# Dots that read the token rows from PSUM, attention on one bank pair, and a first group whose gathers start from one head

## The edit

Every dot reads the tokens' rows from `fB`, which nothing else uses in the groups any more. Attention's turned probabilities go to `fA`, where the scores also are, so the scores of a unit wait for the copy of the turned probabilities of the unit before (`probsT_sb`); scores, maximum and exponential are placed one step later. Gates, merging, projection and the second turned tile use `fA` and `mB` in place of `fA` and `fB`, two steps later. In the first group the queries are placed every 3 steps, not every 4; the expert numbers of head 0 are made alone and handed over with a semaphore of their own, the numbers of head 1 follow, then those of pairs; dots run from step 180 (56 of them, one per step) and the scaled rows from step 190, where they ran from steps 200 and 216. GpSimd gathers the first six `w_v` rows after the first six `w_u` rows.

```diff
 
 
 A0, A_PERIOD = 0, 5
-M0, M_PERIOD = 85, 6
-O0 = 133
-L0 = 149
-K0, K_PERIOD = 161, 4
-
-PS0 = 162
+M0, M_PERIOD = 87, 6
+O0 = 135
+L0 = 151
+K0, K_PERIOD = 163, 4
+
 HAND1 = SLOTS - AHEAD - LEAD
 HAND0 = STEPS - AHEAD - LEAD
 
...
 
 
 T0, T_PERIOD = K0 + 2 * K_PERIOD + 1, 2 * K_PERIOD
-FIRST_LISTS = [spread(T0 + T_PERIOD * h, 1, 3) for h in range(PH)]
-FIRST_IDS = [spread(T0 + T_PERIOD * (2 * q + 1) + 3, 1, 4) for q in range(PAIRS)]
-T_LISTS = FIRST_LISTS[0:2] + [spread(a, 2, 3) for a in (188, 198, 207, 224, 234, 243)]
-T_IDS = FIRST_IDS[0:1] + [spread(a, 2, 4) for a in (204, 230, 248)]
+K_FIRST = 3
+FIRST_LISTS = [spread(K0 + a, gap, 3) for a, gap in
+               ((8, 1), (14, 1), (25, 2), (33, 2), (45, 2), (53, 2), (66, 2), (73, 2))]
+FIRST_ALONE = spread(K0 + 11, 1, 4)
+FIRST_IDS = [spread(K0 + a, gap, 4) for a, gap in ((19, 1), (38, 1), (58, 2), (79, 2))]
+US0, VS0 = K0 + 17, K0 + 27
+T_LISTS = [spread(T0 + T_PERIOD * h, 1, 3) for h in range(2)] + [spread(a, 2, 3) for a in (188, 198, 207, 224, 234, 243)]
+T_IDS = [spread(T0 + T_PERIOD + 3, 1, 4)] + [spread(a, 2, 4) for a in (204, 230, 248)]
 R_LISTS = [spread(a, 3, 3) for a in (8, 26, 44, 62, 80, 98, 116, 132)]
 R_IDS = [spread(a, 2, 4) for a in (35, 71, 107, 141)]
-for lists, ids, due in ((FIRST_LISTS, FIRST_IDS, HAND0), (T_LISTS, T_IDS, HAND0), (R_LISTS, R_IDS, HAND1)):
+for lists, ids, due in ((FIRST_LISTS, FIRST_IDS, US0 + TOPK), (T_LISTS, T_IDS, HAND0), (R_LISTS, R_IDS, HAND1)):
     for q in range(PAIRS):
         assert lists[2 * q][2] < lists[2 * q + 1][0] and lists[2 * q + 1][2] < ids[q][0]
         assert ids[q][3] < due + PSLOTS * q and ids[q][3] < STEPS
         assert q == 0 or ids[q - 1][3] < ids[q][0]
 assert all(a[0] >= T0 + T_PERIOD * h for h, a in enumerate(T_LISTS)) and R_IDS[PAIRS - 1][3] < L0
+assert all(a[0] > K0 + 2 * K_FIRST * h + K_FIRST + 4 for h, a in enumerate(FIRST_LISTS))
+assert FIRST_LISTS[0][2] < FIRST_ALONE[0] and FIRST_ALONE[3] < US0 and US0 + BATCH + 1 < VS0 and VS0 + LEAD <= STEPS
 assert LEAD % BATCH == 0
 
 
...
         mB = ps("mB", 1024)
         m0, m1 = mB[:, 0:512], mB[:, 512:1024]
         turned_to = (mB, fA)
+        front_banks = (fA[:, 0:512], fA[:, 512:1024], m0, m1)
         banks = (fA[:, 0:512], fA[:, 512:1024], fB[:, 0:512], fB[:, 512:1024])
 
         cos_even, cos_odd = acc[:, 0:EVEN], acc[:, 512:512 + HALFK]
...
         qc_sb, s_ps, s_sb = (sem(n) for n in ("qc_sb", "s_ps", "s_sb"))
         gmax_done, gexp_done = sem("gmax_done"), sem("gexp_done")
 
-        handed, h1_handed = sem("handed"), sem("h1_handed")
+        first_handed, handed, h1_handed = sem("first_handed"), sem("handed"), sem("h1_handed")
         u_in = [sem(f"u_landed{i}") for i in range(NU)]
         v_in = [sem(f"v_landed{i}") for i in range(NV)]
         u_free, scaled, y_read = sem("u_free"), sem("scaled"), sem("y_read")
...
                 nc.gpsimd.tensor_copy(KT[64:96, h, :], KT[64:96, 0, :]).then_inc(kr_all, 1)
             def gather_u(g, i):
                 g, i = slot_of(g, i)
-                if i % PSLOTS == 0:
+                if g == 0 and i == 0:
+                    pool.wait_ge(first_handed, 1)
+                elif i % PSLOTS == 0 or g == 0 and i == TOPK:
                     pool.wait_ge(handed, g * TILES * PAIRS + i // PSLOTS + 1)
                 pool.wait_ge(u_free, g * STEPS + i + 1)
                 t, s = divmod(i, SLOTS)
...
                     if has_slot(g, m + LEAD, last):
                         gather_v(g, m + LEAD)
 
-            peer(-1, False)
+            for m in range(STEPS):
+                if 0 <= m - US0 < LEAD + AHEAD:
+                    gather_u(0, m - US0)
+                if m - US0 == NU - 1:
+                    for i in range(NV):
+                        gather_v(0, i)
+                if NV <= m - VS0 < LEAD:
+                    gather_v(0, m - VS0)
             for g in range(GROUPS - 1):
                 peer(g, False)
             peer(GROUPS - 1, True)
...
                         if h % 4 == 3:
                             pe.drain().then_inc(w_free, 1)
                             pe.drain().then_inc(w_free, 1)
-                    if m == a + 2:
+                    if m == a + 3:
                         if qt == 0:
                             pe.wait_ge(q_nope, g * H + h + 1)
                             pe.wait_ge(q_rope, g * H + h + 1)
                         if positive(g * TILES * H + u):
-                            pe.wait_ge(probs_sb, g * TILES * H + u)
+                            pe.wait_ge(probsT_sb, g * TILES * H + u)
                         if u == 0:
                             if positive(g * TILES):
                                 pe.wait_ge(h1T_sb, g * TILES)
...
                         last.then_inc(scores_ps, 1)
                     if m == a + 6:
                         pe.wait_ge(probs_sb, g * TILES * H + u + 1)
-                        if positive(g * TILES * H + u):
-                            pe.wait_ge(probsT_sb, g * TILES * H + u)
-                        if u == 0 and g > 0:
-                            pe.wait_ge(u_free, NU + (g - 1) * STEPS + LEAD + AHEAD)
                         for k in range(TT):
-                            last = tr(fB[:, tok(k)], probs[:, tok(k)])
+                            last = tr(fA[:, tok(k)], probs[:, tok(k)])
                         last.then_inc(probsT_ps, 1)
                     if m == a + 9:
                         pe.wait_ge(probsT_sb, g * TILES * H + u + 1)
...
 
                 for dc in range(KD):
                     a = M0 + M_PERIOD * dc
-                    gb, yb = banks[dc % 2], banks[2 + dc % 2]
+                    gb, yb = front_banks[dc % 2], front_banks[2 + dc % 2]
                     for j in range(2):
                         if m == a + 2 * j:
                             if dc == 0 and j == 0:
...
                         if dc == 0:
                             pe.wait_ge(yT_in, 16 * (g + 1))
                             pe.wait_ge(oT_sb, (g + 1) * TILES)
+                            if g > 0:
+                                pe.wait_ge(y_read, (g - 1) * TILES + 1)
                         if positive(g * KD + dc - 1):
                             pe.wait_ge(m_done, g * KD + dc - 1)
                         w = chunk(g, WM0 + 3 * dc + 2)
...
                         w = chunk(g, WO0 + k)
                         for t in range(TILES):
                             for half in range(2):
-                                last = mm(banks[2 * t + half], mT[:, k, tok(t)], w[:, half * 512:(half + 1) * 512],
+                                last = mm(front_banks[2 * t + half], mT[:, k, tok(t)], w[:, half * 512:(half + 1) * 512],
                                           start=k == 0, stop=k == KD - 1)
                         last.then_inc(w_free, 1)
 
...
                     if m == L0 + 4 + 4 * t:
                         pe.wait_ge(h1_done, g * TILES + t + 1)
                         for k in range(KD):
-                            last = tr((fA, fB)[t][:, tok(k)], h1_front[:, t, tok(k)])
+                            last = tr((fA, mB)[t][:, tok(k)], h1_front[:, t, tok(k)])
                         last.then_inc(h1T_ps, 1)
 
                 for qc in range(2 * PH):
-                    a = K0 + K_PERIOD * qc
+                    a = K0 + (K_PERIOD if g > 0 else K_FIRST) * qc
                     if m == a:
                         if qc == 0:
                             pe.wait_ge(h1T_sb, (g + 1) * TILES)
-                            pe.wait_ge(oT_sb, (g + 1) * TILES)
-                            if g > 0:
-                                pe.wait_ge(y_read, (g - 1) * TILES + 1)
                         if positive(g * 2 * PH + qc - 1):
                             pe.wait_ge(qc_sb, g * 2 * PH + qc - 1)
                         w = chunk(g, WP0 + qc)
...
                 last.then_inc(y_ps, 1)
 
             for m in range(STEPS):
-                if has_slot(-1, m + LEAD, False):
-                    peer(-1, m + LEAD)
                 front(0, m)
+                if 0 <= m - VS0 < LEAD:
+                    peer(0, m - VS0)
                 dft(m)
             for g in range(GROUPS):
                 for m in range(STEPS):
...
                         v.tensor_tensor(qT_g[64:96, h, :], prod[64:96, 0, :], prod[64:96, 1, :],
                                         ALU.add).then_inc(q_rope, 1)
                         dve.drain()
-                    if m == a + 3:
+                    if m == a + 4:
                         dve.wait_ge(scores_ps, g * TILES * H + u + 1)
                         v.reduce_max(nmax[:, u % 2:u % 2 + 1], fA[:, :], AX)
                         dve.drain()
...
                         dve.wait_ge(probsT_ps, g * TILES * H + u + 1)
                         if positive(g * TILES * H + u):
                             dve.wait_ge(pv_ps, g * TILES * H + u)
-                        v.tensor_copy(probsT, fB[:, :]).then_inc(probsT_sb, 1)
```

(122 more changed lines are left out.)

## The program it belongs to

```python
def peer(x, w_q, keys, w_u, w_v):
    xt = x.reshape(T, D)                                     # T = 1024, D = 1024
    q = (xt @ w_q).reshape(T, PEER_HEADS, 2, PEER_HALF)      # 8 heads
    s_half = jnp.einsum('thcd,hcnd->thcn', q, keys)
    sv, si = lax.top_k(s_half, PEER_TOPK)                    # 16 of 128, twice
    cand = (sv[:, :, 0, :, None] + sv[:, :, 1, None, :]).reshape(T, PEER_HEADS, 256)
    cv, ci = lax.top_k(cand, PEER_TOPK)
    ia = jnp.take_along_axis(si[:, :, 0], ci // PEER_TOPK, axis=-1)
    ib = jnp.take_along_axis(si[:, :, 1], ci % PEER_TOPK, axis=-1)
    expert = (ia * PEER_NKEYS + ib).reshape(T, 128)
    gate = jax.nn.softmax(cv, axis=-1).reshape(T, 128)
    # in chunks of 128 tokens
    h = jnp.einsum('cd,ced->ce', xc, w_u[ec])
    a = jax.nn.gelu(h, approximate=False) * gc
    return jnp.einsum('ce,ced->cd', a, w_v[ec])

h = layer_norm(DN_ALPHA * h + (m @ w_out + b_out), ln1_g, ln1_b)   # m: gated attention and DFT
h = layer_norm(DN_ALPHA * h + peer(h, ...), ln2_g, ln2_b)
```

## Where the time went without the edit

| | |
|---|---|
| time, median of 3 runs | 3453.42 us (3446.33 to 3467.12) |
| profiled execution | 3461.75 us, span 3460.0 us |
| busy: PE, DVE, ACT, POOL | 2634.8, 2229.0, 1630.2, 2194.9 us |
| moved by DMA | 1225.08 MB, mean 354 GB/s |
| of it the gathers' queue | 1073.87 MB, 78.7% of 16 engines' span |
| chain that ended last | DMA 31%, POOL 29%, PE 12%, issue 11%, DVE 10% |
| dots, `h1` in PSUM | x538, mean 1216 ns |
| dots, `h1` in SBUF | x486, mean 1223 ns |

### Its profile

How to read it: one execution, slowest core, us unless ns; L and a number is a source line. 1 busy time by engine, 2 the same in 40 slices (tenths; PEclk the granted TensorE clock), 3 DMA queues, 4 the chain that set the end, 5 groups by cost and what they waited for, 6 DMA issues and landing times.

```text
span 3460.0 us, 40740 instructions
## 1 busy us (share of the span) xinstructions
PE 2634.8 (76%) x13952; PEld 2100.4 (61%) x13952; DVE 2229.0 (64%) x5039; ACT 1630.2 (47%) x1844; POOL 2194.9 (63%) x2075
## 2 busy tenths in 40 slices
PE   5998986777788777787887776777887777666666
PEld 3456855556675665575775665566765665555555
DVE  5235139687665677887656677887656677667653
ACT  1122013566554555565555454665545454444445
POOL 3100005777777766777777667777777667777775
PEclk9999998698899897899999996998998885665667
DMA  5202438999999999999999999999999999999998
GB/s 188 85 28 83 147 110 316 409 405 380 400 409 409 409 409 407 400 395 371 406 409 409 409 408 406 405 364 390 410 409 409 409 408 405 409 406 397 409 409 317
DMA packets 341858, 1225.08 MB, mean 354 GB/s; under 512 B 37842, under 2 KB 45523, under 8 KB 341139
## 3 DMA queue, kind: packets, MB, share of 16 engines
q0 software_dynamic: 294912, 1073.87, 78.7%
q1 hardware_dynamic: 34226, 118.98, 9.2%
q10 hardware_dynamic: 12512, 29.63, 2.3%
HBM read 1206.61 MB, written 15.73 MB: 353 GB/s over the span
## 4 chain that ended last, share of the span: by engine, by line
DMA 31%; POOL 29%; PE 12%; issue 11%; DVE 10%; DVEq 4%; ACT 3%; SPq 0%; ACTq 0%; POOLq 0%
DMA rows<-in_peer_u,ids_peer 17%; POOL rows L329 15%; POOL rows L338 14%; DMA rows<-in_peer_v,ids_peer 14%; DVE rows L918 3%; PE fA L550 2%; PE mB L390 2%; ACT av L1142 1%; PE fB L562 1%; PE fA L399 1%; PE fB L399 1%; PE fA L508 1%; DVEq L774 1%; PE mB L596 1%; PE fB L360 1%
## 5 line engine op out<-in xcount | busy, mean ns | idle before, releaser
L631 PE MATMUL acc<-ident,av 128*128 128x128 f32 x8192 | 1379.3, 325 | 710.3 <-ACT av L1142 697.4
L1142 ACT ACTIVATE av<-rows,coef 128x1024 f32<-128x1024 f32 x1024 | 1173.2, 1147 | 1315.6 <-DMA rows<-in_peer_v,ids_peer 1230.4
L631 PEld LDWEIGHTS acc<-ident,av 128*128 128x128 f32 x8192 | 1136.2, 168 | 970.9 <-ACT av L1142 915.8
L329 POOL DMA_INDIRECT rows<-in_peer_u,ids_peer x1024 | 1053.5, 1029 | 755.5 <-DVE ids_peer L889 318.8
L338 POOL DMA_INDIRECT rows<-in_peer_v,ids_peer x1024 | 1093.3, 1068 | 342.7 <-issue 266.0
L918 DVE CUSTOM_DVE_ANT_0 rows<-rows,fB 128x1024 f32<-128x1024 f32 x538 | 650.8, 1216 | 376.7 <-DMA rows<-in_peer_u,ids_peer 373.2
L918 DVE CUSTOM_DVE_ANT_0 rows<-rows,hh 128x1024 f32<-128x1024 f32 x486 | 591.9, 1223 | 349.3 <-DMA rows<-in_peer_u,ids_peer 344.1
L596 PE MATMUL mB<-hT_g,wring 128*128 128x256 f32 x1024 | 252.4, 403 | 1.1 <-ACT hT_g L1104 1.1
L550 PE MATMUL fA<-hT_g,wring 128*128 128x256 f32 x1024 | 237.5, 387 | 0.0
L596 PEld LDWEIGHTS mB<-hT_g,wring 128*128 128x128 f32 x1024 | 205.3, 206 | 30.7 <-ACT hT_g L1104 1.5
L550 PEld LDWEIGHTS fA<-hT_g,wring 128*128 128x128 f32 x1024 | 196.1, 196 | 25.8
(11 more groups left out here) (170 smaller groups left out, 2066.8 us busy)
## 6 DMA issues: line engine op xcount, KB each, us to landing
wring<-in_wstream SPq DMA_DIRECT2D x192, 512.0 KB, 6.8
rows<-in_peer_u,ids_peer POOLq DMA_INDIRECT x1024, 12.6
rows<-in_peer_v,ids_peer POOLq DMA_INDIRECT x1024, 12.7
hT_g<-in_x SPq DMA_DIRECT2D x8, 512.0 KB, 3.7
hres_spill<-KT ACTq DMA_DIRECT2D x8, 512.0 KB, 2.6
hT_spill<-rows ACTq DMA_DIRECT2D x1, 4096.0 KB, 11.1
wring<-in_wstream SPq DMA_DIRECT2D x16, 256.0 KB, 6.1
hh<-hres_spill ACTq DMA_DIRECT2D x4, 1024.0 KB, 8.5
```

The source lines that it names most:

```text
L329: pool.indirect_dma_start(u_rows[:, ring(g, i, NU), :], None, peer_u, bass.IndirectOffsetOnAxis(ap=ids_peer[:, t, s:s + 1], axis=0)).then_ ...
L631: last = mm(acc[:, tok(k)], av[:, i % NAV, tok(k)], ident[:, :], is_transpose=True, start=i % SLOTS == 0 and k % 4 == 0, stop=i % SLOTS == ...
L1142: s.activation(av[:, i % NAV, :], v_rows[:, ring(g, i, NV), :], ACT.Copy, scale=coef[:, b, i % BATCH:i % BATCH + 1]).then_inc(scaled, 1)
```

## Measured

The edit cost 0.93% of the run time.

The changed kernel took 3491.17 us (median of 10 runs, 3481.59 to 3500.89) against 3459.99 us before (10 runs): the ratio is 1.0093, 95% interval 1.0073 to 1.0113. It is slower by about 31 us, where a small gain was forecast. The profiled execution's span went from 3460.0 to 3486.3 us.

A forecast was written before the change was run, and what follows sets the result against it. From about 575 us on, the transfers were taken to bound the kernel. The terms summed as -19 + 20 - 5 = -4 us, given as about 3449 us, with a range of 3408 to 3492 us.

The forecast's parts named there:

- The serial chain: First group's attention, ahead of the gathers: scores wait for the previous unit's copy, 15 x 1.3 = 20 us more.
- The earlier start: First group: head 0 hands over near 502 us, dots begin near 510 us, transfers fill sooner; about 19 us gained.
- The later groups: Later groups: PSUM dots may shorten GpSimd's issues, serial attention may stall VectorE; 5 us of gain for the balance.
- The strongest way to the other side: 48 later attention units: shared banks stall VectorE 1.2 us each, 58 us, about 3507 us; slower by over 0.5%: chance 0.27.

## Afterwards

### Why the prediction was wrong

The main cause of the loss is the first group's attention, which lies ahead of every gather. Its scores and turned probabilities share a bank pair there, so TensorE waits for VectorE's copy in each unit, and with these waits its granted clock fell from 0.95 to 0.70 over the stretch, from 335 us to its end to 0.50, the lower of its two levels (1.2 of 2.4 GHz). The stretch from the first row maximum of the scores to the last, one per unit of attention, grew from 105.9 to 155.5 us. With two bank pairs put back in the first attention alone, the kernel took 3442.2 us in place of 3491.2 us; the shared pair alone, put into the first attention of the kernel before, cost 64 us.

Point by point:

- *The serial chain (in the first attention, the scores of a unit wait for the copy of the unit before), forecast at 20 us of loss, measured at 49.6 us.* This is the step that failed, and the largest miss. The mechanism was right and the term was mis-sized: it counted 15 times a copy and a handover at full clock. At full clock that part is 23.4 us, seen in the changed kernel with matmuls put into TensorE's waits. The other 26.2 us are the clock, a term that the sum put at nothing without a reason: it took the other engines' waits as the whole price of a wait of TensorE. Before, TensorE stood idle once in a unit of 5.60 us (1.05 us, for the exponential). Now it stood idle a second time (1.32 us, for the copy) in a unit of 7.15 us; then its clock fell, the unit's matmuls became twice as long (scores 3.78 us, 1.88 us before), and a unit took 10.11 us.
- *The earlier start (gathers from the numbers of head 0 alone), forecast at 19 us of gain.* This term failed too: by the 57th dot, the first behind the first group's own 56, none of it was left. Its first half came: head 0's numbers were ready 12.6 us after the first top-k, 22.2 us before, the first dot came 171 us after the last row maximum with the first attention undisturbed, 195 us before, and the transfers moved 17 us' worth more from 500 to 560 us. It was then given back: from the last row maximum of the first attention to the 57th dot it took 331.0 us before and 331.2 us with the first attention undisturbed. The traces say where: with all 56 dots placed by step 235, VectorE's last top-k and numbering stand in one piece behind them, with 14.9 us between the starts of the 56th and the 57th dot, 2.6 us before, and the transfers dipped to 309 and 231 GB/s, 14 us' worth. No run spreads these instructions out again, so that they are the whole reason is not shown.
- *The later groups (dots that read PSUM may shorten GpSimd's issues, the serial attention may stall VectorE), forecast at 5 us of gain.* The direction was right and the size too small: the 57th dot to the end took 24.7 us less than before. With the dots of the first three groups' first 162 steps back in SBUF, the same stretch took 31.2 us more than in the changed kernel, and GpSimd's issues a mean of 1.14 to 1.17 us in place of 0.94 to 0.95 us. The Trainium skill, "SBUF — State Buffer", section "Who interferes with whom", says that a VectorE instruction with two SBUF inputs contends with a GpSimd instruction that reads SBUF, and one with at most one SBUF input, outside the modes that use both of VectorE's port pairs, does not; the traces agree, with these issue times.
- *The strongest way to the other side* was placed in the wrong group. It named a stall of VectorE in the 48 later attention units, 58 us. Those groups became faster, and from first to last row maximum their three attentions took 199 to 203 us, 208 to 211 us before. No run takes the shared bank pair out of them alone; with it, and the dots of the first 162 steps back in SBUF, the groups took 6.5 us more than before, which is as much as two profiles of the earlier kernel's groups differ (2787.4 and 2780.6 us). In the later groups TensorE adds the gathered rows between the steps of a unit, and a window from 1560 to 1600 us shows a clock of 0.90 in attention; that this work is what spares them is argued, not shown.

The sum, in the profiles: 49.6 us in the first attention, 1.4 us more up to the 57th dot, less 24.7 us in the groups, is 26.3 us, where -4 us were forecast. The three terms missed by 30, 20 and 20 us; that the second and the third miss cancel is luck. With the first attention repaired, the rest of the change is a gain: 3442.2 us, 0.9954 (0.9938 to 0.9969) of the kernel before.

### What to carry to other kernels

A wait put into TensorE's order can be priced twice where TensorE paces the stretch: once for its length, and once more if the granted clock falls to its lower level, where every matmul of this stretch took twice as long; look at the granted clock of that stretch, not at the busy share. A buffer that is to be kept free for a later stage need not be given up in an earlier stage which doesn't overlap with it. An earlier start of transfers can be given back later: look for a long piece of other work, behind the early part, on the engine that frees their buffers.

### What the runs showed of the hardware

Work that nobody reads made a kernel faster: 32 matmul calls, put into waits of TensorE, kept its clock at 0.99 over the first attention and saved 32 us. In the changed kernel without them the clock was full from 295 to 315 us and stayed at 0.50 from 335 to 395 us, the end of the stretch, while 17.6 of every 20 us counted as busy. With the first attention's code unaltered, another profile had 166.3 us for the stretch in place of 155.5 us, so the time lost this way varies. The Trainium skill, "TensorE: Matmul & The Clock Gate", section "A second HAM failure mode: psum-queue depth-cycling", tells of a kernel that idles briefly between groups of matmuls while it cycles through PSUM banks, and whose clock swings between its two levels; the trace agrees that short idle spells go with both levels (windows at 0.50 and at 1.00 in one attention, with spells of 1.05 and 1.32 us in a unit ahead of the fall), though here in float32, and with the clock staying down for 60 us.

A dot of two SBUF operands and one of an SBUF and a PSUM operand take the same time on VectorE (1223 and 1217 ns), and still they differ in what they do to the gathers that GpSimd issues beside them. Not every issue grows: the median is 0.94 us with either, but with the dots in SBUF 30% of the issues from 700 to 1100 us took over 1.1 us, up to 2.0 us, and with the dots in PSUM 2%, up to 1.3 us.
